# Split halves of twenty weight tiles: when they are made and stored, in a hybrid streaming-encoder kernel

## The chip, the cores and the metric

The kernel runs on the 8 cores of one Trainium2 chip. The metric is the device time in microseconds of the slowest core. A core has five engines with a queue of their own: TensorE (PE; its weight loads are PEld), VectorE (DVE), ScalarE (ACT), GpSimd (POOL) and SyncE (SP), which here issues every DMA. Engines meet at semaphores, and each executes its queue in order.

## The reference

One layer over 2048 rows of 1024 columns: h = RMSNorm(x), one wide input projection of h, three token mixers (a gated short convolution, an HGRN2 recurrence, a gated DeltaNet), a gated merge, an output projection, the residual and a last RMSNorm, all in float32.

```python
h = rmsnorm(x, norm_w[l])
proj = jnp.einsum('bsd,dc->bsc', h, w_in[l])
y_a = a_b * causal_dwconv(a_c * a_x, conv_a[l]) * silu(a_z)
o_b = hgrn2_chunked(qb, kb, vb, log_f)            # S = diag(f) S + k v^T
qkv = silu(causal_dwconv(concat([c_q, c_k, c_v]), conv_c[l]))
o_c = gated_delta_chunked(qc, kc, vc, log_a, beta) # S = a (I - beta k k^T) S + beta k v^T
merged = g0 * y_a + g1 * y_b + g2 * y_c
x = x + merged @ w_o
```

## The kernel before, in words

Each core owns 256 rows and computes both recurrences over all rows before them too, so that no core waits for another; rows that do not exist are zeros. A core works in three phases. The first, "states" (`plan_states`, L2309), runs over four blocks of 512 rows. The second and third ("own" and "end") do what is needed for the own rows alone. The change is in the first phase, in its first two blocks.

**A block.** Twenty weight tiles of 1024 x 128 are used per block: twelve "kv" tiles (keys and values of the DeltaNet), each by one unit of 24 matmuls with 512 columns, then four "f" tiles together and four "i" tiles together (HGRN2 gates and values), by four units each. Precise products come from three rounded ones: weight and row are each split in a high half (the value rounded) and a low half (the rest), and high x high, high x low and low x high are added. So a tile in use holds both halves: 1.05 MB in one of eight slots (`w_split`; slot n % 8).

**Weights.** The class `Units` (L77) lists units and, in `loads`, tiles in the order of use; load n of the first block is 0 to 19, of the second 20 to 39, and so on. In the first block the exact tile (0.52 MB) is loaded, ScalarE rounds it to the high half (`w_high`, L975) and GpSimd subtracts that from it for the low half (`w_low`, L1595); the pair is stored to a scratch in DRAM (`store_split`, L574) and the later three blocks load the pair from there (`weights`, L584). A load into a slot waits until the last unit on the slot's tile is done, and, by `wait_split_out` (L578), until the slot's store has landed; a first load from the scratch waits for that tile's store.

**The order.** A plan is written out ahead, one list per engine (`Plan`, L266). `Ring.load_free` puts a load on SyncE's list as soon as the unit ahead of it in the plan frees a slot, `Ring.split_some` (called twice per large unit) orders at most one split more than is due, among the loads planned by the call before, and `Ring.store_some` puts stores on SyncE's list one split behind. Large units have two halves; each half is a "gap" (40 per block). Behind each half stand the steps that tables assign to that gap: those of the DeltaNet windows (`window_steps`, 10 gaps per 128 rows), those falling due from earlier units (`finish_unit`), and `extra`, which holds the loads of the next block's rows (`rows_in`, L568, four DMAs of 0.52 MB), their squares on ScalarE and VectorE, and no more. The unit `sum` adds the squares up over the partitions; after it come rstd and eight scalings (`scale_h`, L1266).

**A kv unit behind its products.** ScalarE copies the bank into one of two buffers (`take_kv`, L1025), VectorE convolves into one of two others (`conv`, L1298, after the store from that buffer two units before has landed), ScalarE computes the sigmoid one unit later, GpSimd multiplies (`silu_kv`, L1605), SyncE stores (`store_kv`, L594). There are three product banks.

**A window** of the DeltaNet goes through DRAM on SyncE's queue: `blocks_out` (L629), `small_in` (L635), `small_out` (L641), `turned_in`, `inverse_in`. `clear_inverses` (L562) fills the inverse scratch with zeros by two DMAs of 0.52 MB, ahead of the first block; `small_out` of the first window and the first window's exponentials wait for it.

Of the kernel before, what the change touches and what calls it, by code (L numbers as in the profile page):

```python
# [32 lines left out]
SLOTS = 8  # L33
# [43 lines left out]
class Units:  # L77
# [5 lines left out]
    def __init__(self, dm):  # L83
        self.list, self.loads, self.last_use, self.no = [], [], [], {}
        self.phase_end, self.block_end = [], []
        for b in range(dm.blocks):
            if b == 0:
                self.add("sum", (0,))
            for t in range(dm.kv):
                self.add("kv", (b, t), [dm.tile["c_k"] + t])  # L90
                if t == 1 and b > 0:
                    self.sums(4 * b - 1)
                if t == 2 and b > 0:
                    self.add("hs", (4 * b - 1,))
                if t in (2, 4, 6):
                    self.add({2: "ba", 4: "ba_turn", 6: "decay"}[t], (b,))
                if t == 8 and b + 1 < dm.blocks:
                    self.add("sum", (b + 1,))
# [64 lines left out]

    def is_split(self, n):

        return self.once <= n < self.first_whole
# [111 lines left out]
class Ring:  # L278
# [14 lines left out]
    def store_some(self, plan, upto):  # L293

        for n in range(self.stored, min(upto, self.units.once)):
            plan.do("sp", "store_split", n)
        self.stored = max(self.stored, min(upto, self.units.once))
# [252 lines left out]
def loads(p, sp):  # L550
# [23 lines left out]
    def store_split(n):  # L574
        sp.wait_ge(S["w_low"], n + 1)
        sp.dma_start(D["split"][U.loads[n]], B["w_split"][:, :, n % SLOTS, :, :].bitcast(F32)).then_inc(S["split_out"][n % SLOTS], 16)

    def wait_split_out(n):  # L578

        for m in (n - SLOTS, n - U.once):  # L580
            if 0 <= m < U.once:
                sp.wait_ge(S["split_out"][m % SLOTS], 16 * (m // SLOTS + 1))

    def weights(n):  # L584
        if n >= SLOTS:
            sp.wait_ge(S["unit"], U.last_use[U.load_before(n)] + 1)
        wait_split_out(n)
# [106 lines left out]
def products(p, pe):  # L694
# [10 lines left out]
    def unit(u, part):  # L705
# [3 lines left out]
        if part == 0:  # L709
            if u >= BANKS:  # L710
                p.wait_taken(pe, u - BANKS)
            if U.whole(n) or U.is_split(n):
                p.wait_landed(pe, n, tiles)
            else:
                pe.wait_ge(S["w_low"], n + tiles)
            if kind == "kv" and args[1] == 0 and b > 0:
                p.wait_split(pe, b)
# [838 lines left out]
def pools(p, pool):  # L1556
# [38 lines left out]
    def w_low(n):  # L1595
        pool.wait_ge(S["w_high"], n + 1)
# [712 lines left out]
def plan_states(dm, units, ring):  # L2309
# [14 lines left out]
    do("sp", "clear_inverses")  # L2324
    gaps = 2 * (dm.kv + 8)
    windows, extra = place_windows(dm, gaps // 2, (-2, -1), gaps // 4), {}
    for b in range(1, dm.blocks):
        for g, steps in place_windows(dm, gaps * b, range(4 * (b - 1), 4 * b), gaps // 4).items():
            windows.setdefault(g, []).extend(steps)
    for b in range(dm.blocks):  # L2330
        at = gaps * b
        if b + 1 < dm.blocks:

            extra.setdefault(at + 1, []).append(("sp", "rows_in", b + 1))
            for k in range(dm.kt):
                steps = extra.setdefault(at + 6 + k, [])
# [153 lines left out]
```

## Time and profile before

| what | value |
|---|---|
| median of 3 runs (lowest, highest) | 1381.11 us (1380.9, 1389.78) |
| the profiled execution | 1381.31 us |
| its span, core 0 (slowest of 8) | 1379.5 us |
| spans of the other cores | 1360.2 to 1376.2 us |
| PE, DVE, ACT, POOL busy | 1182.3, 846.6, 488.2, 276.1 us |
| DMA, all queues | 218.75 MB, mean 159 GB/s |

The profile shows one execution on core 0. Times count from the span's start. "Busy" is the time in which an engine executes; idle time in front of an instruction is put down to what released it. A granted clock of 1.00 is 2.4 GHz for TensorE, half of it 1.2 GHz. In DMA rows the last number is the median time from issue to landing.

### The profile page before, as it was taken

The page shows a single profiled execution, that of the slowest core. Times are in us where ns is not written, and L with a number is a line of the kernel's source. Part 1 is how long each engine was busy: PE and PEld are TensorE (multiplying, and loading weights), DVE is VectorE, ACT ScalarE, POOL GpSimd, SP SyncE. Part 2 cuts the span into 40 slices and gives each one's busy share as a digit, 9 for nine tenths or more (in the row PEclk, how much of TensorE's full clock was granted, in tenths as well). Part 3 has the DMA queues.
Part 4 walks back from the last instruction along what each step waited for, and adds up shares of the span by engine and source line. Part 5 has one row for each costly group of instructions (what it writes and reads, how often), then busy time and mean ns, then how long its engine had stood idle before and what let it go on. Part 6 is the DMA issues. An engine that isn't in the chain of part 4 may idle for free. (4 is left out here: it accounts for less than half of the span.)

```text
span 1379.5 us, 18032 instructions; the slowest of 8 cores (1360.2 to 1379.5 us)
## 1 busy us (share of the span) xinstructions
PE 1182.3 (86%) x6230; PEld 962.7 (70%) x6230; DVE 846.6 (61%) x2299; ACT 488.2 (35%) x1284; POOL 276.1 (20%) x182
## 2 busy tenths in 40 slices
PE   3929487989969798997889999785999997999998
PEld 1717376768858677876777777674867885888883
DVE  6459866469778576787867568673744542444231
ACT  5334323345432335533324443222433313444100
POOL 3634531212212121221212222111010002100000
PEclk9968788989999899999989999797999999999999
DMA  7988416865611765551274554128456523544630
GB/s 255 282 247 233 130 41 184 279 194 158 191 45 41 262 225 157 174 163 42 89 266 144 165 179 125 47 86 274 126 163 193 153 86 129 179 130 142 223 113 30
DMA packets 185290, 218.75 MB, mean 159 GB/s; under 512 B 56944, under 2 KB 139760, under 8 KB 185200
## 3 DMA queue, kind: packets, MB, share of 16 engines
q1 hardware_dynamic: 185200, 217.61, 50.9%
q8 instruction: 50, 0.82, 0.2%
q14 instruction: 40, 0.33, 0.1%
HBM read 164.89 MB, written 52.69 MB: 158 GB/s over the span
## 5 line engine op out<-in xcount | busy, mean ns | idle before, releaser
L738 PE MATMUL proj<-kept_h_high,kept_w_split 128*128 128x512 f32 x768 | 274.0, 423 | 41.0 <-ACT states_craw L1035 17.8
L741 PE MATMUL proj<-kept_w_split,kept_h_high 128*128 128x512 f32 x512 | 182.9, 424 | 32.4 <-POOL kept_w_split L1598 20.0
L738 PEld LDWEIGHTS proj<-kept_h_high,kept_w_split 128*128 128x128 f32 x768 | 154.3, 201 | 80.3 <-ACT states_craw L1035 18.7
L724 PE MATMUL proj<-kept_xr,kept_w_whole 128*128 128x256 f32 (+1 forms) x768 | 181.1, 388 | 15.1 <-PEq L2378 15.1
L724 PEld LDWEIGHTS proj<-kept_xr,kept_w_whole 128*128 128x128 f32 x768 | 144.4, 194 | 34.5 <-issue 15.3
L738 PE MATMUL proj<-kept_h_low,kept_w_split 128*128 128x512 f32 x384 | 157.6, 410 | 0.0
L741 PEld LDWEIGHTS proj<-kept_w_split,kept_h_high 128*128 128x128 f32 x512 | 103.4, 202 | 56.2 <-issue 23.4
L1608 POOL TENSOR_TENSOR states_cv<-states_cv,states_craw 128x512 f32<-128x512 f32 x48 | 72.4, 1508 | 328.1 <-ACT states_craw L1043 328.1
L1285 DVE SCALAR_TENSOR_TENSOR states_cv<-states_craw,kept_cols,states_cv 128x256 f32<-128x256 f32 x288 | 132.8, 527 | 0.0
L1282 DVE TENSOR_SCALAR states_cv<-states_craw,kept_cols 128x256 f32<-128x256 f32 x96 | 42.0, 478 | 113.4 <-DMA kv_scratch<-states_cv 102.9
L741 PE MATMUL proj<-kept_w_split,kept_h_low 128*128 128x512 f32 x256 | 105.6, 412 | 0.0
L738 PEld LDWEIGHTS proj<-kept_h_low,kept_w_split 128*128 128x128 f32 x384 | 77.7, 202 | 15.1 <-issue 0.7
L1628 POOL TENSOR_TENSOR windows_dec<-windows_dec,kept_causal 128x1024 f32<-128x1024 f32 x16 | 38.1, 2380 | 232.7 <-ACT windows_dec L1131 232.7
L1146 ACT ACTIVATE windows_W<-G 128x256 f32<-128x256 f32 (+1 forms) x96 | 36.1, 382 | 121.0 <-PE G L889 96.0
L889 PEld LDWEIGHTS G<-windows_TT,windows_ak 128*128 128x128 f32 x512 | 63.7, 197 | 16.3 <-issue 12.1
L889 PE MATMUL G<-windows_TT,windows_ak 128*128 128x64 f32 x512 | 63.5, 278 | 12.1 <-ACT windows_dec L1131 10.5
L914 PE MATMUL G<-windows_vt,windows_R 128*128 128x128 f32 x256 | 38.0, 312 | 29.3 <-DVE windows_R L1461 29.3
L1623 POOL TENSOR_TENSOR windows_la<-kept_causal,windows_la_parts 128x1024 fp32r<-128x1024 f32 x32 | 60.8, 1921 | 0.0
L914 PEld LDWEIGHTS G<-windows_vt,windows_R 128*128 128x128 f32 x256 | 36.9, 225 | 32.1 <-issue 31.3
L741 PEld LDWEIGHTS proj<-kept_w_split,kept_h_low 128*128 128x128 f32 x256 | 52.2, 204 | 9.7
L1425 DVE TENSOR_TENSOR windows_part<-windows_X,windows_XI 64x14 f32<-64x14 f32 (+6 forms) x224 | 47.4, 212 | 17.3 <-ACT windows_XI L1177 11.2
L1477 DVE SCALAR_TENSOR_TENSOR windows_S<-windows_S,windows_col,N 128x128 f32<-128x128 f32 x120 | 32.3, 341 | 41.5 <-PE N L942 41.5
(269 smaller groups left out, 2106.5 us busy)
## 6 DMA issues: line engine op xcount, KB each, us to landing
kept_w_split<-split_scratch SPq DMA_DIRECT2D x60, 1024.0 KB, 8.0
kept_w_whole<-w_tiles SPq DMA_DIRECT2D x84, 512.0 KB, 4.5
split_scratch<-kept_w_split SPq DMA_DIRECT2D x20, 1024.0 KB, 11.4
kv_scratch<-states_cv SPq DMA_DIRECT2D x48, 256.0 KB, 5.5
kept_w_exact<-w_tiles SPq DMA_DIRECT2D x20, 512.0 KB, 12.7
kept_xr<-x_turned SPq DMA_DIRECT2D x16, 512.0 KB, 14.6
blocks_scratch<-windows_ak SPq DMA_DIRECT2D x16, 512.0 KB, 3.4
windows_vin<-kv_scratch SPq DMA_DIRECT2D x16, 512.0 KB, 6.9
```

The lines of the kernel that those rows point to most:

```text
L724: x = mm(p.result(u)[:, 0:cols.stop - cols.start], w[:, at, k, :], h[:, k, cols], start=(k == 0), stop=(k == KT - 1))
L738: x = mm(p.result(u)[:, 0:cols.stop - cols.start], w[:, s, k, :], h[:, k, cols], start=start, stop=stop)
L741: x = mm(p.result(u)[:], h[:, k, at:at + P], w[:, s:s + 4, k, :], start=start, stop=stop)
L889: x = mm(G[g][:, h % 4, 0:P // 2].rearrange("p (a b) -> p a b", b=b), ak[:, h, :], free_ap(TT[:, h, :], 0, [[2 * b, P // (2 * b)], [1, b]] ...
L914: x = mm(G[g][:, h % 4, :], B["R"][:, h, :], B["vt"][:, h, :], start=True, stop=True)
L1146: fn(four(B["W"], g)[rows], G[g][rows, :, 0:P // 2], ACT.Copy).then_inc(S["w_ready"], 1)
L1282: x = ts(out[:, cut], src(i * half, half), w, None, ALU.mult)
L1285: x = stt(out[:, cut], src(i * half + j, half), w, out[:, cut], ALU.mult, ALU.add)
L1425: tt(part[:, 0:j, 0:n], free_ap(X[:], j, [[SUB, j], [0, n]]), free_ap(XI[:], j * SUB + j + 1, [[0, j], [1, n]]), ALU.mult).then_inc(S["x_s ...
L1608: tt(cv, cv, B["craw"][:, q % 2, 0:BLK], ALU.mult).then_inc(S["silued_kv"], 1)
L1623: x = tt(B["la"][:, i, :, :], over_heads(B["causal"][:], V), free_ap(B["la_parts"][:, i, v, :].bitcast(F32), 0, [[1, V], [0, P]]), ALU.mult)
L1628: tt(B["dec"][:], B["dec"][:], over_heads(B["causal"][:], V), ALU.mult).then_inc(S["dmask"], 1)
```

## The change

Tiles of the first block at even places (0, 2, ... 18 in the block's order) are split and stored in the first block as before. Those at odd places are split in the first block for use there and not stored; in the second block they are loaded exact again, split again, and stored then. `is_split(n)` says whether load n comes from the scratch, `is_stored(n)` whether it is stored; counts of the low halves and of a slot's stores replace n + 1. Next rows' loads in the first block move from its second half-unit (gap 1) to its seventh (gap 6), with their squares 5 gaps later, and the unit `sum` from behind kv unit 8 to behind kv unit 10. The clear of the inverse scratch moves from ahead of the first block to gap 12. The second to fourth blocks keep their places for rows and sums.

```diff
--- before.py
+++ after.py
@@ -94,7 +94,7 @@
                     self.add("hs", (4 * b - 1,))
                 if t in (2, 4, 6):
                     self.add({2: "ba", 4: "ba_turn", 6: "decay"}[t], (b,))
-                if t == 8 and b + 1 < dm.blocks:
+                if t == (10 if b == 0 else 8) and b + 1 < dm.blocks:
                     self.add("sum", (b + 1,))
 
             f, i = (self.load([dm.tile[name] + j for j in range(4)]) for name in ("b_f", "b_i"))
@@ -161,9 +161,21 @@
     def end_phase(self):
         self.phase_end.append(len(self.list))
 
+    def is_stored(self, n):
+
+        return n < self.first_whole and n // self.once == n % self.once % 2
+
     def is_split(self, n):
 
-        return self.once <= n < self.first_whole
+        return n < self.first_whole and n // self.once > n % self.once % 2
+
+    def splits_upto(self, n):
+
+        return sum(1 for m in range(n + 1) if not self.is_split(m))
+
+    def stores_upto(self, n):
+
+        return sum(1 for m in range(n + 1) if self.is_stored(m) and m % SLOTS == n % SLOTS)
 
     def whole(self, n):
 
@@ -292,9 +304,10 @@
 
     def store_some(self, plan, upto):
 
-        for n in range(self.stored, min(upto, self.units.once)):
-            plan.do("sp", "store_split", n)
-        self.stored = max(self.stored, min(upto, self.units.once))
+        for n in range(self.stored, upto):
+            if self.units.is_stored(n):
+                plan.do("sp", "store_split", n)
+        self.stored = max(self.stored, upto)
 
     def split_some(self, plan, u):
 
@@ -572,19 +585,21 @@
             sp.dma_start(B["xr"][:, 2 * j:2 * j + 2, :], io["x_turned"][b, :, 2 * j:2 * j + 2, :]).then_inc(S["x_in_h"][j], 16)
 
     def store_split(n):
-        sp.wait_ge(S["w_low"], n + 1)
+        sp.wait_ge(S["w_low"], U.splits_upto(n))
         sp.dma_start(D["split"][U.loads[n]], B["w_split"][:, :, n % SLOTS, :, :].bitcast(F32)).then_inc(S["split_out"][n % SLOTS], 16)
 
     def wait_split_out(n):
 
-        for m in (n - SLOTS, n - U.once):
-            if 0 <= m < U.once:
-                sp.wait_ge(S["split_out"][m % SLOTS], 16 * (m // SLOTS + 1))
+        if U.is_stored(U.load_before(n)):
+            sp.wait_ge(S["split_out"][U.load_before(n) % SLOTS], 16 * U.stores_upto(U.load_before(n)))
+        if U.is_split(n):
+            m = n % U.once + n % U.once % 2 * U.once
+            sp.wait_ge(S["split_out"][m % SLOTS], 16 * U.stores_upto(m))
 
     def weights(n):
         if n >= SLOTS:
             sp.wait_ge(S["unit"], U.last_use[U.load_before(n)] + 1)
-        wait_split_out(n)
+            wait_split_out(n)
         if U.is_split(n):
             sp.dma_start(B["w_split"][:, :, n % SLOTS, :, :].bitcast(F32), D["split"][U.loads[n]]).then_inc(S["w_in"][n % SLOTS], 16)
         else:
@@ -709,10 +724,9 @@
         if part == 0:
             if u >= BANKS:
                 p.wait_taken(pe, u - BANKS)
-            if U.whole(n) or U.is_split(n):
-                p.wait_landed(pe, n, tiles)
-            else:
-                pe.wait_ge(S["w_low"], n + tiles)
+            p.wait_landed(pe, n, tiles)
+            if not all(U.whole(m) or U.is_split(m) for m in range(n, n + tiles)):
+                pe.wait_ge(S["w_low"], U.splits_upto(n + tiles - 1))
             if kind == "kv" and args[1] == 0 and b > 0:
                 p.wait_split(pe, b)
         s = n % SLOTS
@@ -1593,7 +1607,7 @@
         tt(B["w_ba_low"][:], B["w_ba"][:], B["w_ba_high"][:].bitcast(F32), ALU.subtract).then_inc(S["ba_w"], 1)
 
     def w_low(n):
-        pool.wait_ge(S["w_high"], n + 1)
+        pool.wait_ge(S["w_high"], U.splits_upto(n))
         low = B["w_split"][:, 1, n % SLOTS, :, :]
         tt(low, B["w_exact"][:, 1, n % SLOTS, :, :], B["w_split"][:, 0, n % SLOTS, :, :].bitcast(F32), ALU.subtract).then_inc(S["w_low"], 1)
 
@@ -2321,19 +2335,20 @@
             do("dve", "add_square", 0, k)
     do("dve", "bounds_begin")
     ring.load_free(plan, 0)
-    do("sp", "clear_inverses")
     gaps = 2 * (dm.kv + 8)
     windows, extra = place_windows(dm, gaps // 2, (-2, -1), gaps // 4), {}
     for b in range(1, dm.blocks):
         for g, steps in place_windows(dm, gaps * b, range(4 * (b - 1), 4 * b), gaps // 4).items():
             windows.setdefault(g, []).extend(steps)
+    extra[12] = [("sp", "clear_inverses")]
     for b in range(dm.blocks):
         at = gaps * b
         if b + 1 < dm.blocks:
 
-            extra.setdefault(at + 1, []).append(("sp", "rows_in", b + 1))
+            begin_at = at + (6 if b == 0 else 1)
+            extra.setdefault(begin_at, []).append(("sp", "rows_in", b + 1))
             for k in range(dm.kt):
-                steps = extra.setdefault(at + 6 + k, [])
+                steps = extra.setdefault(begin_at + 5 + k, [])
                 steps.append(("act", "square_h", b + 1, k))
                 if k > 0:
                     steps.append(("dve", "add_square", b + 1, k))
```

## Rows read from the trace of the kernel before

**Rows 1.** Cores: span and mean granted TensorE clock, slowest core of eight.

```profile
core 0: 1379.5 us, clock 0.929
```

**Rows 2.** Stretches: length; PE, PEld, DVE, ACT, POOL busy; PEclk; DMA share; GB/s.

```profile
33.00:104.00 71.00, 42.11 (x172) 31.33 (x172) 35.52 (x66) 28.80 (x57) 35.87 (x18) 0.81 0.91 260
104.00:146.00 42.00, 36.97 (x152) 29.96 (x152) 39.10 (x64) 20.01 (x42) 22.58 (x11) 0.91 0.85 225
...
234.00:300.00 66.00, 61.78 (x344) 49.65 (x345) 33.97 (x114) 24.49 (x70) 13.11 (x8) 0.95 0.78 237
300.00:365.00 65.00, 61.96 (x352) 52.42 (x351) 54.49 (x164) 31.11 (x86) 17.46 (x10) 0.95 0.51 166
```

**Rows 3.** Waits, 0 to 220 us: total us, times, longest (last: SyncE's queue).

```profile
DVE states_cv L1282 <- DMA kv_scratch<-states_cv: 35.8, 5, 19.9
...
PE proj L741 <- POOL kept_w_split L1598: 20.0, 1, 20.0
...
PE proj L738 <- ACT states_craw L1035: 17.3, 1, 17.3
...
PE proj L779 <- issue: 12.5, 1, 12.5
...
SPq L576 <- POOL kept_w_split L1598: 57.7, 14, 12.6
```

**Rows 4.** DMA issues, 0 to 100 us (first two) and 107 to 143 us (last).

```profile
split_scratch<-kept_w_split SPq DMA_DIRECT2D x12, 1024.0 KB, 16.1
...
kv_scratch<-states_cv SPq DMA_DIRECT2D x4, 256.0 KB, 14.7
...
kv_scratch<-states_cv SPq DMA_DIRECT2D x4, 256.0 KB, 5.4
```

**Rows 5.** Timeline of VectorE: start, us, instruction, idle before and its releaser.

```profile
127.56 1.63 DVE L1282 TENSOR_SCALAR states_cv<-states_craw,kept_cols 128x256 f32<-128x256 f32 x2 [2.15 <-DMA kv_scratch<-states_cv]
129.11 4.60 DVE L1285 SCALAR_TENSOR_TENSOR states_cv<-states_craw,kept_cols,states_cv 128x256 f32<-128x256 f32 x6
...
134.04 1.40 DVE L1271 SCALAR_TENSOR_TENSOR kept_xr<-kept_xr,kept_cols,states_acc 128x512 f32<-128x512 f32 x2
...
135.89 2.45 DVE L1285 SCALAR_TENSOR_TENSOR states_cv<-states_craw,kept_cols,states_cv 128x256 f32<-128x256 f32 x6
```

**Rows 6.** Timeline of GpSimd, one subtraction for a low half.

```profile
129.68 2.56 POOL L1598 TENSOR_TENSOR kept_w_split<-kept_w_exact,kept_w_split 128x1024 fp32r<-128x1024 f32 x1 [0.90 <-ACT kept_w_split L977]
```

**Rows 7.** Timeline of ScalarE: kv copies of first, seventh, twelfth unit, second block; inverse.

```profile
33.03 0.58 ACT L1035 ACTIVATE states_craw<-proj 128x512 f32<-128x512 f32 x1
...
104.04 0.59 ACT L1035 ACTIVATE states_craw<-proj 128x512 f32<-128x512 f32 x1
...
145.67 0.59 ACT L1035 ACTIVATE states_craw<-proj 128x512 f32<-128x512 f32 x1
...
243.92 0.59 ACT L1035 ACTIVATE states_craw<-proj 128x512 f32<-128x512 f32 x1
...
380.64 0.42 ACT L1177 ACTIVATE windows_XI<-windows_X 64x256 f32<-64x256 f32 x1 [7.11 <-DVE windows_X L1412]
```

**Rows 8.** Two lines of the code: duration in ns, min/median/max, first and last start.

```profile
L1598 POOL TENSOR_TENSOR kept_w_split<-kept_w_exact,kept_w_split x20: 2338/2402/2853, 14.8 to 160.8; 128x1024 fp32r<-128x1024 f32 x20
...
L977 ACT ACTIVATE kept_w_split<-kept_w_exact x20: 1039/1046/1063, 13.6 to 152.9; 128x1024 fp32r<-128x1024 f32 x20
```

**Rows 9.** Waits of SyncE's queue, 236 to 402 us: total us, times, longest.

```profile
SPq L639 <- DMA blocks_scratch<-windows_ak: 23.4, 3, 17.3
```

**Rows 10.** Timeline of TensorE, second block, three starts after a wait.

```profile
282.89 0.80 PE L738 MATMUL proj<-kept_h_high,kept_w_split 128*128 128x512 f32 x1 [3.20 <-DVE kept_SH L1377]
...
377.54 0.47 PE L741 MATMUL proj<-kept_w_split,kept_h_high 128*128 128x512 f32 x1 [0.54 <-DMA kept_w_split<-split_scratch]
...
401.95 2.26 PE L914 MATMUL G<-windows_vt,windows_R 128*128 128x128 f32 x9 [8.70 <-DVE windows_R L1461]
```

**Rows 11.** Timeline of SyncE's queue: load of the second block's last tile.

```profile
370.37 0.53 SPq L589 DMA_DIRECT2D kept_w_split<-split_scratch  x1
```

## The prediction

> **What bounds the kernel now.** I read first the spans of the cores: core 0 is the slowest with 1379.5 us [rows 1]. Then the busy times by stretch [rows 2]. From 300 to 365 us TensorE is busy 62.0 of 65 us: in the second block, and by its like in the later ones, the products are the bound, and another engine counts only where TensorE waits for it. The first block is different. From 33 to 104 us TensorE works 42.1 of 71 us, while the DMA engines are busy 91% of the time at 260 GB/s.
>
> The waits of the first 220 us say what it stood for [rows 3]: 17.3 us for ScalarE's copy out of a product bank, 12.5 us ahead of the decay products, 20.0 us for the low half of a weight tile. Behind the first stands a chain: VectorE's convolution writes one of two buffers, and waits until the store of that buffer two units before has landed, 35.8 us in five waits; with it wait the sigmoid, the copy and the bank. These kv stores take 14.7 us to land in the first 100 us, beside twelve stores of split halves that take 16.1 us each; from 107 to 143 us the same kv store lands in 5.4 us [rows 4]. SyncE itself stands 57.7 us in fourteen waits for low halves before it may issue their stores [rows 3]. So the first block's projections are late because of DMA traffic, and the split halves are the largest part of it.
>
> One more limit lies close behind. From 104 to 146 us VectorE is busy 39.1 of 42 us [rows 2], and its convolution is stretched: six multiply-adds take 2.45 us undisturbed, and 4.60 us while GpSimd computes a low half [rows 5, 6].
>
> **First block: the stores.** Ten of the twenty stores of 1.05 MB leave it (10.5 MB). I go by the pace of the units. ScalarE's copies of the first seven kv units begin at 33.03 to 104.04 us: six intervals of 11.8 us. The next five, to 145.67 us, take 41.6 us, 8.3 us each [rows 7]. In that later part the kv stores land fast and VectorE hardly pauses, so 8.3 us is the pace that VectorE and GpSimd allow as they get in each other's way; the twenty splits of this block stay, so the pace stays too. Six intervals at 8.3 us are 49.8 us instead of 71.0: 21.2 us gained. In the later part a wait of 2.15 us for a kv store [rows 5] goes as well: 23.3 us.
>
> Against that by bytes: 260 GB/s over 71.0 us is 18.5 MB. Some five and a half stores (5.8 MB) leave this stretch, and the clear of the inverse scratch (1.05 MB) comes into it: 13.7 MB. At 260 / 0.91 = 286 GB/s, all engines busy, that needs 48 us. The two limits lie together, so a little queueing remains, and I take off 1.3 us. **Term one: −22 us.** Bounds: no gain beyond TensorE's three waits of 17.3, 12.5 and 20.0 us, 49.8 us in all; and if the 3.1 MB of rows and clear, which now run in the middle of the stretch, cost their whole 11 us there, and queueing as much again as I took off, 10 us.
>
> **First block: what is moved.** Next rows' four loads go 5 half-units later in SyncE's queue, behind further weight loads and stores and ahead of the second kv store; squares, the sum unit and the scaling follow. The scaling is eight operations of 0.70 us on VectorE [rows 5], 5.6 us. They now stand behind the eleventh convolution, six of them (4.2 us) stood ahead of it: the last split, which waits on ScalarE behind that convolution's sigmoid, gains up to 4.2 us of queue, and the first forget gates after it lose as much. I count 0; bounds −4 and +5. The clear's two DMAs leave the queue ahead of the first store and come back at the seventh unit; their result is first needed by the window exponentials near the end of the projections, so nothing waits for it, and its bytes are in the sum above. The 20.0 us wait for the low half of tile 19 stays: its load waits for the twelfth unit, and ScalarE and GpSimd reach it behind the eleventh unit's sigmoid and silu. It moves with the units.
>
> **Second block: what is added.** Ten odd tiles come in exact (0.52 MB instead of 1.05) and are split and stored there: 5.2 MB of loads less, 10.5 MB of stores more, ten copies on ScalarE (1.04 us each) and ten subtractions on GpSimd (2.40 us each) [rows 8]. The two engines are busy 31.1 and 17.5 of 65 us there [rows 2], so their own 10 and 24 us are covered. Three prices are left.
>
> (a) VectorE. One low half cost the convolution 4.60 − 2.45 = 2.15 us [rows 5]; ten cost 21.5 us if each hits a busy VectorE that TensorE is waiting for, nothing if each falls into a pause. VectorE pauses 32 of 66 us from 234 to 300, and 10.5 of 65 from 300 to 365; TensorE is the bound in both [rows 2]. I take 4 us, a fifth, since the waits of TensorE for VectorE are short there. The Trainium skill (SBUF — State Buffer, "Who interferes with whom") calls the port pair of the two engines an exclusive lock: whoever comes second is blocked for the whole instruction. The trace agrees nearly, 2.15 us lost to a subtraction of 2.56 us [rows 6]; by the whole lock the upper end would be 24 us and the fifth 5 us.
>
> (b) The start of the block. There SyncE waits 17.3 us until the window's blocks have landed [rows 9], behind eight weight loads and the rows, and TensorE later waits 3.20 us for VectorE at 282.89 us [rows 10], which I lay to it. Three new stores against four halved loads put 1 to 2 MB more in front, 4 to 7 us at 286 GB/s; passed on at 3.2 of 17.3 it is 1 us, in full 7. I take 2; bounds 0 and 7.
>
> (c) The last tile of the block. Its 1.05 MB load is issued at 370.37 us [rows 11], and the unit that needs it starts at 377.54 us after a wait of 0.54 us for it [rows 10]. Now ScalarE's copy comes in order behind the copy of the inverse, 380.64 + 0.42 us [rows 7]; with 1.04 and 2.40 us the half is there at 384.5 us, 7 us late. But TensorE stands 8.70 us until 401.95 us [rows 10] for VectorE's last level of the inverse, and VectorE is until then at the forget gates of a unit already done. The delay fits into that: 0, and 7 if that cover is gone.
>
> Each new store makes SyncE wait for a low half, with the window's hops queued behind it. The stores are planned a half-unit or more behind their splits, and the next load of such a slot some five units later, so I count 0 here and price it as a rival. **Term two: 4 + 2 + 0 = +6 us**, bounds 0 and 35.5 (21.5 + 7 + 7).
>
> **The sum.** The profiled execution took 1381.31 us, 1.8 us around its span of 1379.5, and is 0.2 us above the median of 1381.11. Span 1379.5 − 22 + 6 = 1363.5, with 1.8 us around it 1365.3 us.
>
> **Rival one: DMA was nearly all of it.** The 8.3 us pace itself still holds late landings. Then the waits of 17.3 and 12.5 us go entirely and that of 20.0 us shrinks to about 13, as SyncE no longer stands for odd tiles: −37 us, with +6: 1350 us. For it speaks that TensorE's share in the first part is low at 91% DMA [rows 2]; against it that VectorE was in use 93% (39.1 of 42) in the later part.
>
> **Rival two: the wait changes place.** VectorE is in use 54.5 of 65 us from 300 to 365 us [rows 2]. If seven of the ten splits fall where it has no pause for them, they cost 7 × 2.15 = 15 us on the path; with 2 us from the start of the block −22 + 17 = −5: 1376 us. For it: an engine in use 84% has little room for what also holds it; against it: it waits on others there, and TensorE does not wait on it for long but once.
>
> **Rival three: slower.** SyncE becomes the place. A store that stands for its low half also holds the hops of the window (blocks out, small in, inverse out and in), which go through the same queue. Ten waits of 57.7 / 14 = 4.1 us [rows 3] are 41 us; if all come through to TensorE, −22 + 41 = +19: 1400 us. It is slower from the point where 22 of the 41 us come through. For it: the 17.3 us that SyncE stands in one such hop already; against it: low halves in the second block are not late from loads, and the split is ordered ahead of its store.
>
> **How the numbers follow.** A measurement of this kernel can tell about 1%, 13.8 us, from no change. Chances: forecast 0.45, rival one 0.22, rival two 0.25, rival three 0.08. The forecast's own range is 1354 to 1376 (its first term half as large or half as large again); 0.27 of its 0.45 lies under 1367.3. Faster by over 1%: 0.27 + 0.22 = 0.49. Slower by over 1%: most of rival three, 0.07. Within: 0.44. The range runs from 1349, just under rival one, to 1388, past rival two and short of rival three; outside lie rival three and about 0.1 beyond the edges.
>
> **What would show it.** Right: the twelfth kv copy near 123 us instead of 145.67, and the second block's first copy near 222 instead of 243.92 us [rows 7]; the waits of 17.3 and 12.5 us mostly gone; VectorE's wait for kv stores in the first block under 15 us instead of 35.8; the second block 4 to 8 us longer, with more convolutions of 4.6 us; third and fourth block unchanged. Wrong in term one: kv intervals still near 11 us early, or near 6. Wrong in term two: new TensorE waits for low halves in the second block, over 20 us of SyncE waiting there for low halves, or the 8.70 us wait grown.

## The result, and the profile after

The changed kernel takes 1390.75 us (median of 19 runs) against 1383.52 us of the kernel before (19 runs): a ratio of 1.0054, with a 95% interval of 1.0036 to 1.0071. The forecast was 1365.3 us, so it missed by more than the whole gain that it named, in sign as well, and the time lies above the upper end of 1388 us. Some executions of any of these kernels run longer while some cores show a lower granted clock: the ratios leave them out, and of the profiles behind the tables below, that of e1 has such cores only after its third block, that of e2 two of them in its second (248 and 250 us; the other six 236.8).

I cut the span into blocks: from the span's start to ScalarE's copy of the second block's first kv unit, from there to the third block's, and from there to the fourth's. The mean over the eight cores is steadier than one core:

| mean of 8 cores, us | first block | second block | third block | copy of the twelfth kv unit |
|---|---|---|---|---|
| before | 241.1 | 237.9 | 236.7 | 145.3 |
| after | 229.3 | 258.2 | 238.3 | 132.7 |
| difference | −11.8 | +20.3 | +1.6 | −12.6 |

The third block has the same work in both, so some 2 us are what such a length differs by anyway. The question is therefore double: why the first block gained half of the 22 us, and why the second lost three times the 6 us.

The spans of the cores, of the changed kernel (the slowest is core 6; the rows below are of core 0, as they were of before):

```profile
core 0: 1377.5 us, clock 0.930
...
core 6: 1391.9 us, clock 0.928
```

The copies of the kv units on ScalarE, of the changed kernel (first, seventh and twelfth unit, then the first of the second and of the third block), to read against [rows 7]:

```profile
32.51 0.58 ACT L1049 ACTIVATE states_craw<-proj 128x512 f32<-128x512 f32 x1
...
93.24 0.59 ACT L1049 ACTIVATE states_craw<-proj 128x512 f32<-128x512 f32 x1
...
134.09 0.59 ACT L1049 ACTIVATE states_craw<-proj 128x512 f32<-128x512 f32 x1
...
231.39 0.59 ACT L1049 ACTIVATE states_craw<-proj 128x512 f32<-128x512 f32 x1
...
492.42 0.59 ACT L1049 ACTIVATE states_craw<-proj 128x512 f32<-128x512 f32 x1
```

The six early intervals take 60.7 us here instead of 71.0, and 49.8 was forecast. The busy times of four stretches of the changed kernel, columns as in [rows 2]:

```profile
33.00:104.00 71.00, 56.50 (x225) 43.15 (x226) 49.51 (x79) 31.12 (x61) 42.52 (x20) 0.86 0.81 209
104.00:134.00 30.00, 21.95 (x90) 17.08 (x89) 29.48 (x52) 16.99 (x32) 13.52 (x8) 0.89 0.62 163
...
227.00:300.00 73.00, 60.83 (x346) 49.27 (x344) 47.33 (x128) 30.50 (x81) 23.11 (x13) 0.93 0.79 237
300.00:365.00 65.00, 60.43 (x330) 51.25 (x330) 54.96 (x134) 31.44 (x79) 23.47 (x13) 0.89 0.51 157
```

From 33 to 104 us TensorE is busy 56.5 us instead of 42.1 and the DMA share is 0.81 instead of 0.91. Then VectorE is busy 29.48 of 30 us: there the first block is held by that engine, as it was before (39.10 of 42 us [rows 2]), and the last five intervals hardly changed. The waits of the changed kernel up to 226 us, and the one of SyncE's queue, to read against [rows 3]:

```profile
PE proj L768 <- DVE states_acc L1278: 21.4, 2, 13.4
...
DVE states_cv L1296 <- DMA kv_scratch<-states_cv: 20.7, 5, 11.4
...
PE proj L752 <- ACT states_craw L1049: 10.6, 1, 10.6
...
PE proj L755 <- POOL kept_w_split L1612: 9.9, 1, 9.9
...
SPq L589 <- POOL kept_w_split L1612: 34.2, 10, 8.3
```

TensorE's waits of 17.3, 12.5 and 20.0 us became 10.6, 2.8 and 9.9. But of its 21.4 us for VectorE's sums of squares (L768), 8.05 us are new: they stand in front of the unit `sum` at 123.40 us, and its other wait of 13.4 us has its like in before (13.5 us). The six multiply-adds of VectorE's convolution are stretched more than before. Before, in the first block and then in the second (count, busy us, mean ns):

```profile
L1285 DVE SCALAR_TENSOR_TENSOR states_cv<-states_craw,kept_cols,states_cv 128x256 f32<-128x256 f32 x72 | 40.1, 622 | 0.0
...
L1285 DVE SCALAR_TENSOR_TENSOR states_cv<-states_craw,kept_cols,states_cv 128x256 f32<-128x256 f32 x72 | 29.5, 477 | 0.0
```

After, in the same two blocks, each with the subtractions on GpSimd:

```profile
L1299 DVE SCALAR_TENSOR_TENSOR states_cv<-states_craw,kept_cols,states_cv 128x256 f32<-128x256 f32 x72 | 55.9, 841 | 0.0
L1612 POOL TENSOR_TENSOR kept_w_split<-kept_w_exact,kept_w_split 128x1024 fp32r<-128x1024 f32 x22 | 54.8, 2503 | 24.9 <-ACT kept_w_split L991 24.8
...
L1299 DVE SCALAR_TENSOR_TENSOR states_cv<-states_craw,kept_cols,states_cv 128x256 f32<-128x256 f32 x72 | 40.1, 623 | 0.0
L1612 POOL TENSOR_TENSOR kept_w_split<-kept_w_exact,kept_w_split 128x1024 fp32r<-128x1024 f32 x8 | 19.2, 2395 | 19.5 <-ACT kept_w_split L991 19.4
```

The same 72 instructions cost 15.8 us more in the first block and 10.6 us more in the second (three of the second block's ten subtractions start before its first copy, on this core, and count in the first row; one of them runs across the border and counts in both). In the timeline of VectorE of the changed kernel one sees both kinds and two waits:

```profile
76.80 0.62 DVE L1296 TENSOR_SCALAR states_cv<-states_craw,kept_cols 128x256 f32<-128x256 f32 x2 [11.40 <-DMA kv_scratch<-states_cv]
...
108.00 5.64 DVE L1299 SCALAR_TENSOR_TENSOR states_cv<-states_craw,kept_cols,states_cv 128x256 f32<-128x256 f32 x6
...
233.40 4.58 DVE L1299 SCALAR_TENSOR_TENSOR states_cv<-states_craw,kept_cols,states_cv 128x256 f32<-128x256 f32 x6
...
241.64 2.46 DVE L1299 SCALAR_TENSOR_TENSOR states_cv<-states_craw,kept_cols,states_cv 128x256 f32<-128x256 f32 x6
...
258.95 1.53 DVE L1439 TENSOR_TENSOR windows_part<-windows_X,windows_XI 64x14 f32<-64x14 f32 x1 [4.12 <-ACT windows_XI L1191]
...
265.47 0.19 DVE L1439 TENSOR_TENSOR windows_part<-windows_X,windows_XI 64x36 f32<-64x36 f32 x1
```

The convolution at 108.00 us takes 5.64 us, while GpSimd first multiplies (109.33 us, 1.49 long) and then subtracts (110.80 us, 2.56 long); that at 241.64, with GpSimd idle, takes 2.46. The small step of the inverse takes 1.53 us at 258.95, again beside work of GpSimd, and 0.19 at 265.47, on a wider tile.

The second block's new places are two. The timeline of ScalarE around 257 us, of the changed kernel:

```profile
256.96 1.06 ACT L991 ACTIVATE kept_w_split<-kept_w_exact 128x1024 fp32r<-128x1024 f32 x1 [12.10 <-DMA kept_w_exact<-w_tiles]
...
257.98 0.65 ACT L1160 ACTIVATE windows_W<-G 128x256 f32<-128x256 f32 x2
```

And that of TensorE there:

```profile
258.41 1.86 PE L917 MATMUL G<-windows_R,windows_W 128*64 128x64 f32 x15 [6.86 <-ACT windows_W L1160]
```

ScalarE stands 12.10 us for an exact tile that has not landed. Behind it in its order stand the copies of the window, and TensorE waits 6.86 us for them, VectorE 4.12. The waits of the changed kernel from 226 to 490 us:

```profile
ACT kept_w_split L991 <- DMA kept_w_exact<-w_tiles: 13.1, 2, 12.1
...
PE G L928 <- DVE windows_R L1475: 8.6, 2, 4.3
PE G L917 <- ACT windows_W L1160: 6.9, 1, 6.9
...
PE proj L755 <- POOL kept_w_split L1612: 6.2, 1, 6.2
...
SPq L589 <- POOL kept_w_split L1612: 11.3, 4, 4.6
```

The 6.2 us are the last tile's low half, at 387.94 us; the 8.70 us wait of [rows 10] is among those of L928 and has at most 4.3 us left. SyncE stands only 11.3 us for low halves. In the mean over the cores, TensorE's pauses of more than 0.9 us in the second block grew from 21.5 to 37.2 us, by 15.7 of the 20.3 us. By what ended them, three waits make up nearly all of that: 7.7 us for the window's copies on ScalarE (none before); 7.1 us for the last low half, while the 8.7 us behind it shrank to 4.4; and 4.3 us, on every core, for VectorE at the inverse of an earlier window (L928 again; a wait of 2.1 us on one core alone before). Its time at the granted clock of 1.2 GHz there grew from 35.4 to 51.6 us, and slower products are what I lay the other some 5 us to; no run here separates that.

### The profile page after: what moved, and what is told of

Same layout as the page of the kernel before. It is cut to its first block and busy times, and to the rows that moved or that the text cites. A ratio compares the mean times of both kernels' runs of the same rounds, so it can differ in the third digit from the quotient of the medians.

```text
span 1391.9 us, 18107 instructions; the slowest of 8 cores (1368.2 to 1391.9 us)
## 1 busy us (share of the span) xinstructions
PE 1195.1 (86%) x6230; PEld 972.4 (70%) x6230; DVE 883.4 (63%) x2299; ACT 498.3 (36%) x1294; POOL 298.6 (21%) x192
## 5 line engine op out<-in xcount | busy, mean ns | idle before, releaser
L752 PE MATMUL proj<-kept_h_high,kept_w_split 128*128 128x512 f32 x768 | 272.6, 421 | 30.4 <-ACT states_craw L1049 11.2
L755 PE MATMUL proj<-kept_w_split,kept_h_high 128*128 128x512 f32 x512 | 187.3, 433 | 26.6 <-POOL kept_w_split L1612 15.1
L1299 DVE SCALAR_TENSOR_TENSOR states_cv<-states_craw,kept_cols,states_cv 128x256 f32<-128x256 f32 x288 | 162.9, 631 | 0.0
L755 PEld LDWEIGHTS proj<-kept_w_split,kept_h_high 128*128 128x128 f32 x512 | 106.2, 207 | 51.7 <-issue 17.7
L1622 POOL TENSOR_TENSOR states_cv<-states_cv,states_craw 128x512 f32<-128x512 f32 x48 | 69.6, 1450 | 298.6 <-ACT states_craw L1057 298.6
L1296 DVE TENSOR_SCALAR states_cv<-states_craw,kept_cols 128x256 f32<-128x256 f32 x96 | 42.1, 479 | 101.4 <-DMA kv_scratch<-states_cv 93.0
L1612 POOL TENSOR_TENSOR kept_w_split<-kept_w_exact,kept_w_split 128x1024 fp32r<-128x1024 f32 x30 | 74.0, 2475 | 56.1 <-ACT kept_w_split L991 55.9
L903 PEld LDWEIGHTS G<-windows_TT,windows_ak 128*128 128x128 f32 x512 | 66.7, 205 | 22.2 <-issue 16.6
L903 PE MATMUL G<-windows_TT,windows_ak 128*128 128x64 f32 x512 | 66.5, 286 | 18.1 <-ACT windows_dec L1145 15.1
L928 PE MATMUL G<-windows_vt,windows_R 128*128 128x128 f32 x256 | 39.3, 318 | 29.5 <-DVE windows_R L1475 29.5
L1439 DVE TENSOR_TENSOR windows_part<-windows_X,windows_XI 64x14 f32<-64x14 f32 (+6 forms) x224 | 52.0, 232 | 19.4 <-ACT windows_XI L1191 13.4
L928 PEld LDWEIGHTS G<-windows_vt,windows_R 128*128 128x128 f32 x256 | 37.7, 230 | 32.9 <-issue 32.2
```

What stands on the lines that cost most here:

```text
L752: x = mm(p.result(u)[:, 0:cols.stop - cols.start], w[:, s, k, :], h[:, k, cols], start=start, stop=stop)
L755: x = mm(p.result(u)[:], h[:, k, at:at + P], w[:, s:s + 4, k, :], start=start, stop=stop)
L903: x = mm(G[g][:, h % 4, 0:P // 2].rearrange("p (a b) -> p a b", b=b), ak[:, h, :], free_ap(TT[:, h, :], 0, [[2 * b, P // (2 * b)], [1, b]] ...
L928: x = mm(G[g][:, h % 4, :], B["R"][:, h, :], B["vt"][:, h, :], start=True, stop=True)
L1296: x = ts(out[:, cut], src(i * half, half), w, None, ALU.mult)
L1299: x = stt(out[:, cut], src(i * half + j, half), w, out[:, cut], ALU.mult, ALU.add)
```

## The experiments

Eleven kernels ran, each with its row in this table (mean of eight cores, us, by the same copies); four of them were timed often enough for a ratio, which stands with them, and the block lengths of all are from one execution each.

| run | first block | second block | third block |
|---|---|---|---|
| e1 spread alone | 230.1 | 260.8 | 239.8 |
| e2 moves alone | 238.6 | 239.8 | 239.7 |
| e3 no stores in the second block | 230.8 | 249.5 | 240.0 |
| e5 no subtractions in the second block | 229.5 | 249.4 | 235.8 |
| e6 neither | 227.5 | 236.8 | 238.2 |
| e7 all twenty stored in the second block | 228.1 | 271.4 | 239.7 |
| e8 splits ordered later | 228.0 | 253.3 | 236.6 |
| e9 after, no subtractions in the first block | 216.9 | 260.3 | 237.1 |
| e10 before, no subtractions in the first block | 226.6 | 239.4 | 236.8 |
| e11 moves, low halves on VectorE | 242.4 | 238.2 | 237.5 |
| e12 six tiles late, splits later | 230.4 | 251.2 | 237.4 |

The first block is the same program in after, e3, e5, e6 and e8, but for the two or three splits of the second block that fall into its end: 227.5 to 230.8 us, so again some 3 us are no difference.

**e1, the spread without the moves.** From after; rows, `sum` and clear go back to their places.

```diff
-                if t == (10 if b == 0 else 8) and b + 1 < dm.blocks:
+                if t == 8 and b + 1 < dm.blocks:
+    do("sp", "clear_inverses")
-    extra[12] = [("sp", "clear_inverses")]
-            begin_at = at + (6 if b == 0 else 1)
+            begin_at = at + 1
```

> The change without its moves: next rows at gap 1, the sum behind unit 8, the clear ahead of the first block; stores spread as in the change. Means over the 8 cores from the profiles: second block's first kv copy at 241.1 us before and 229.3 us after the change; length of the second block 237.9 us before and 258.2 us after. Theory A (the four row loads, moved ahead of the second kv store, hold that store back, 11.4 us of VectorE's wait in the first block): without the moves the first block ends 3 to 6 us earlier still, near 225 us. Theory B (the moves help, since rows and clear crowd the start): it ends later, 233 to 238 us. Both: the second block stays at 255 to 260 us.

The ratio to before, 1.0135 (0.992 to 1.0351), decides nothing; the blocks do: 230.1 and 260.8 us, as after. Both effects come with the spread alone.

**e2, the moves without the spread.** From before, with the change's places of rows, `sum` and clear alone.

```diff
-                if t == 8 and b + 1 < dm.blocks:
+                if t == (10 if b == 0 else 8) and b + 1 < dm.blocks:
-    do("sp", "clear_inverses")
+    extra[12] = [("sp", "clear_inverses")]
+            begin_at = at + (6 if b == 0 else 1)
```

> The kernel before with the moves alone: rows at gap 6, sum behind unit 10, clear at gap 12; all twenty pairs stored in the first block. Theory A: the first block ends where it did or later, 241 to 247 us. Theory B: it ends 3 to 8 us earlier, 233 to 238 us. Both: the second block stays at 238 us, so the time is within 0.5% of before by A and 0.3 to 0.6% under it by B.

238.6 us for the first block, 2.5 below before, and 239.8 for the second: hardly out of the scatter. The ratio, 1.0116 (1.0002 to 1.0229), shows no gain. The moves are worth about nothing, as counted.

**e3, no stores in the second block.** From after. The odd tiles are loaded exact and split there as in after, but not stored; the third and fourth block load their even neighbour's pair, the same bytes.

```diff
-        return n < self.first_whole and n // self.once == n % self.once % 2
+        return n < self.once and n % 2 == 0
-            m = n % U.once + n % U.once % 2 * U.once
+            m = n % U.once - n % U.once % 2
...
```

> The change without the ten stores of the second block: the odd tiles are split there and not stored, and the third and fourth block load the even neighbour's pair in their place. This leaves out 10.5 MB of DMA and the SyncE waits for low halves in the second block, and keeps all ten splits. Theory C (traffic: the stores at the start of the second block hold back the exact tile for which ScalarE stands 12.1 us, and the window's blocks): the second block shortens from 258 us to 241 to 247 us. Theory D (port: the ten subtractions hold up VectorE): it stays at 253 to 258 us. First block 229 us by both.

The second block takes 249.5 us: ten stores cost 8.7. In the waits from 226 to 490 us ScalarE's standing for exact tiles shrinks to this, and TensorE's wait for the window copies (6.9 us; 7.7 in the mean over the cores) is gone, while that for the last low half stays (6.2 us). So the stores' price here is nearly that one wait:

```profile
ACT kept_w_split L991 <- DMA kept_w_exact<-w_tiles: 4.9, 2, 2.9
```

**e5, no subtractions in the second block.** From after; GpSimd fills those low halves with zeros instead of subtracting, and everything else stays.

```diff
     def w_low(n):
         pool.wait_ge(S["w_high"], U.splits_upto(n))
         low = B["w_split"][:, 1, n % SLOTS, :, :]
+        if n >= U.once:
+            pool.memset(low.bitcast(F32), 0.0).then_inc(S["w_low"], 1)
+            return
```

> The change with the ten low halves of the second block filled with zeros by GpSimd instead of subtracted (the subtraction is left out there; a fill reads nothing). All loads, stores, waits and ScalarE copies stay. Means over 8 cores. If the subtractions hold up VectorE for the 11.6 us that stayed when the stores were left out (249.5 against 237.9 us), the second block goes from 258.2 to 246 to 250 us. If instead ScalarE's copies and the exact tiles' landings cost them, it stays at 255 to 258 us.

249.4 us: ten subtractions cost 8.8. ScalarE still stands 11.2 us at one exact tile, and TensorE still waits 8.2 us for the window's copies (mean of the cores). Its waits for VectorE at the windows' inverse shrink from 8.7 to 4.1 us, that for the last low half from 7.1 to 5.4. The convolution of the second block is back at 29.5 us on core 0, as it was without any split there:

```profile
L1299 DVE SCALAR_TENSOR_TENSOR states_cv<-states_craw,kept_cols,states_cv 128x256 f32<-128x256 f32 x72 | 29.5, 476 | 0.0
```

**e6, neither.** Both edits together (the work left out is that of e3 and of e5).

```diff
+        return n < self.once and n % 2 == 0
...
+        if n >= U.once:
+            pool.memset(low.bitcast(F32), 0.0).then_inc(S["w_low"], 1)
+            return
```

> Neither the stores nor the subtractions of the second block (third and fourth block load the even neighbour's pair; the low halves are filled with zeros). What is left of the addition: ten exact loads in place of pairs and ten ScalarE copies. Port theory: second block at 238 to 241 us, as before the change. ScalarE theory (in-order copies waiting for landings): 246 to 250 us.

236.8 us, as before the change. So the ten exact loads (fewer bytes than pairs), the ten copies on ScalarE and the fills together cost nothing that shows, and the stores and the subtractions are all of it: 8.7 and 8.8 us when one of the two is taken away, 12.6 and 12.7 us when the other is already gone.

**e7, all twenty tiles stored in the second block.** The first block stores no split at all.

```diff
-        return n < self.first_whole and n // self.once == n % self.once % 2
+        return n < self.first_whole and n // self.once == 1
...
```

> All twenty tiles split twice and stored in the second block: no split store in the first block, twenty splits and stores in the second. If split stores still bind the first block after the change, it ends 6 to 11 us earlier again (218 to 223 us); if VectorE and GpSimd bind it, it ends at 226 to 230 us. Second block: if the price is by the tile, 237.9 + 2 x 20.3 = 278 us; if only the burst at its start counts, under 268 us.

The first block takes 228.1 us, no less than with ten stores, though its twelfth kv copy comes at 126.8 instead of 132.7 us. The DMA share from 33 to 104 us is now 0.56 and VectorE is in use 59.36 of 71 us; below it, two of the waits up to 220 us:

```profile
33.00:104.00 71.00, 61.56 (x255) 47.63 (x256) 59.36 (x94) 35.20 (x67) 45.02 (x22) 0.93 0.56 126
...
DVE states_cv L1296 <- DMA kv_scratch<-states_cv: 11.7, 6, 7.3
...
PE proj L752 <- ACT states_craw L1049: 2.5, 1, 2.5
```

The ten stores that after keeps did still bind the early units: without them the six early intervals take 52.9 us instead of 59.4, and TensorE's wait for ScalarE's copy 2.5 us instead of 10.6. It is not the convolution: that of the first six units takes 22.1 us here and 22.2 us in after on core 0, whose six intervals are 53.3 and 60.7 us. The gain of 5.9 us is lost behind the twelfth copy, where the block takes 101.3 instead of 96.6 us. Five splits of the second block fall in there instead of two or three; that they are the cause is not shown. The second block pays 33.5 us for twenty tiles, not twice 20.3.

**e8, splits ordered later in the second block.** From after; a split there is ordered six calls behind its load instead of one, so that ScalarE meets it when the tile has landed.

```diff
...
-        upto = min(us.first_whole, max(needed, min(self.settled, self.split + SPLITS)))
+        old = self.settled if self.split < us.once else self.older[0]
+        upto = min(us.first_whole, max(needed, min(old, self.split + SPLITS)))
...
+        self.older = self.older[1:] + [self.loaded]
```

> The change with the second block's splits ordered three units later, so that ScalarE reaches them when their exact tile has landed. If ScalarE standing for a landing (12.1 us for the fourth odd tile on core 0) is the place where the stores' traffic costs time, the second block shortens from 258.2 to 249 to 253 us, and ScalarE's wait for exact tiles falls under 3 us. If the traffic costs through the window's own hops, it stays at 256 to 259 us.

253.3 us: 4.9 of the 20.3 come back. ScalarE's standing and the 6.9 us of TensorE are gone. The subtractions and stores come later too, so this is not the price of the standing alone; the last tile's low half, for one, is now later, by the waits of TensorE from 226 to 490 us:

```profile
PE proj L759 <- POOL kept_w_split L1616: 12.6, 1, 12.6
```

**e9 and e10, no subtractions in the first block.** From after and from before; the fill of e5, for the first block's tiles.

```diff
+        if n < U.once:
+            pool.memset(low.bitcast(F32), 0.0).then_inc(S["w_low"], 1)
+            return
```

> The change with the twenty subtractions of the first block left out (zeros filled instead); loads, stores, copies and waits stay. If GpSimd's subtractions and VectorE's convolutions in each other's way bind the first block after the change, it ends well under 229 us: 12 to 20 us earlier, 209 to 217 us. If traffic or ScalarE binds it, it ends at 224 to 229 us.

> The kernel before with the same subtractions left out and all twenty pairs stored in the first block. If traffic alone bound the first block before the change, it ends at 238 to 241 us, as with them. If the two limits add up, 225 to 232 us.

The subtractions cost 14.5 us in before (241.1 to 226.6) and 12.4 us in after (229.3 to 216.9); taking ten stores away gains 11.8 us with them and 9.7 us without them. Over the block the two limits nearly add. By parts of the block it looks different (mean of 8 cores, us):

| run | six early intervals | next five | from the twelfth kv copy to the second block's first |
|---|---|---|---|
| before | 70.1 | 42.4 | 95.8 |
| e10 before, no subtractions | 67.3 | 35.3 | 91.1 |
| after | 59.4 | 40.9 | 96.6 |
| e9 after, no subtractions | 52.3 | 35.1 | 96.5 |
| e7 no stores | 52.9 | 40.7 | 101.3 |

In the early units, where stores held VectorE, the subtractions cost 2.8 us before the change and 7.1 us after it; after, e3, e5, e6 and e8, which share these units, lie between 58.4 and 59.4 us there. The convolution of the first block, after with fills, then before with fills:

```profile
L1299 DVE SCALAR_TENSOR_TENSOR states_cv<-states_craw,kept_cols,states_cv 128x256 f32<-128x256 f32 x72 | 33.6, 533 | 0.0
```

```profile
L1285 DVE SCALAR_TENSOR_TENSOR states_cv<-states_craw,kept_cols,states_cv 128x256 f32<-128x256 f32 x72 | 31.6, 509 | 0.0
```

Against 55.9 and 40.1 us with the subtractions, they stretch the convolution by 22.3 us in after and by 8.5 us in before (22.7 and 10.8 in the mean over the cores).

**e11, the low halves on VectorE.** From e2; of the twenty subtractions the first five stay on GpSimd, fifteen go to VectorE, so that GpSimd reads less beside the convolution.

```diff
-                plan.do("pool", "w_low", n)
+                plan.do("pool" if n < 5 else "dve", "w_low", n)
...
```

> A version meant to be faster: the kernel before with the moves of the change, and with the subtractions from the sixth tile on made by VectorE in its own order (fifteen of about 1.2 us) instead of by GpSimd. If the port costs VectorE about 2.1 us per subtraction in the first block, that block ends 5 to 12 us earlier than 241.1 us and the ratio to before is 0.991 to 0.997. If VectorE then stands for ScalarE's copies and their landings, it ends at 240 us or later.

A first block of 242.4 us and a ratio of 0.9982 (0.9911 to 1.0052): no gain. The fifteen take 20.3 us on VectorE, and TensorE waits 14.1 us for one of them; VectorE's waits for kv stores (34.4 us) are those of before.

**e12, six tiles late.** From e8; only six odd tiles among the twelve kv tiles are stored in the second block.

```diff
+    def late(self, n):
+        return n % 2 if n % self.once < 12 else 0
...
-        return n < self.first_whole and n // self.once == n % self.once % 2
+        return n < self.first_whole and n // self.once == self.late(n)
...
```

> The change with only the six odd kv tiles split and stored in the second block (f and i tiles are all stored in the first, where DMA is light behind the projections), and with the second block's splits ordered three units later. First block 229 to 232 us by both theories. If the price in the second block goes by the tile, 237.9 + 0.6 x 20.3 - 5 = 245 us, and the ratio to before is 0.995 to 1.000; if the start of the block carries it, 250 to 254 us and 0.999 to 1.004.

The first block keeps the gain (230.4 us), the second still costs 13.3 us more than before, nearly what ten tiles cost in e8 (15.4), so the price does not go by the tile; and the ratio is 0.9976 (0.9908 to 1.0044): as before, within its interval. No version tried is shown to beat the kernel before.

## Why the prediction was wrong, point by point

**What bounds the first block: right, and half of the story.** Fewer stores shortened the waits named. VectorE's wait for kv stores fell from 35.8 to 20.7 us (under 15 was forecast), and the twelfth copy came 12.6 us earlier.

**Term one, −22 us; measured −11.8.** The step that failed is "Six intervals at 8.3 us are 49.8 us". By the mean over the cores they took 59.4 us (70.1 before), 9.9 each; the next five went from 42.4 to 40.9 us. Two terms under that step were wrong. The first is "a little queueing remains", taken at 1.3 us: e7, without the ten stores that stayed, takes 52.9 us, so these still held 6.5 us. The second is "the twenty splits of this block stay, so the pace stays too", which took the cost of a split to be fixed: in the six intervals the subtractions cost 2.8 us in before (e10) and 7.1 us in after (e9), 4.3 us more. Together that is 10.8 us for the 9.6 us that were missing, so the two overlap a little. That the waits for stores had covered the subtractions until then, and no longer do, is how I read the second. Over the whole block their price did not grow (14.5 and 12.4 us), and the convolution's longer stretch is not the stores' leaving alone: in the mean over the cores the convolution takes 43.4 us in before and 55.6 us in after, and already 50.8 us with the moves alone (e2), 49.3 us with the spread alone (e1).

**The moves, 0: right in the sum.** e2 has −2.5 us; e1 ends the block within 0.8 us of after. They were not without effect: the sum unit's new wait of 8.05 us is theirs (7.31 us on core 0 of e2, none in e1), and VectorE's waits for kv stores in the first block are 13.0 us in e1 and 19.2 us in after (mean of the cores). What the moves gain against these, no run here singles out.

**Term two (a), VectorE, 4 us; measured 8.8 to 12.7 (e5 and e6).** The mechanism was the right one, its size was off. The price of one was right: 4.58 − 2.46 = 2.12 us in the second block. Wrong was "I take 4 us, a fifth". A fifth is near what before pays in its first block, by e10: 8.5 us for subtractions of 47.1 us, 0.18, in a block where VectorE stood long for stores. In the second block of after the convolution lost 10.6 us to eight subtractions of 19.2 us, 0.55, and in its first block 22.3 us to nineteen of 48.0 us, 0.46. And "the waits of TensorE for VectorE are short there" did not keep it off the path: 4.6 us of the 8.8 that e5 gains are TensorE's waits for VectorE at the windows' inverse, and 1.7 us its wait for the last low half; where the rest lies is not shown. The Trainium skill (SBUF — State Buffer, "Who interferes with whom") says that a VectorE instruction with two SBUF inputs contends with a GpSimd instruction that reads SBUF, not with one that only writes there. These runs agree: with fills in place of subtractions the convolution of the second block takes 29.5 us (e5), the same as in before, which splits nothing there.

**Term two (b), the start of the block, 2 us, at most 7; measured 8.7 to 12.6 (e3 and e6), beyond its bound.** I had priced the place that was late in before, SyncE's hop to the window's blocks. The new wait is another: ScalarE's copy of an exact tile, in order, for a landing. The sentence "their own 10 and 24 us are covered" counted the work of ScalarE and not its standing: 12.10 us with the window's copies behind it. e6 shows ScalarE's work covered indeed; e3 shows the standing to be the stores' doing, and nearly all of their price of 8.7 us to be TensorE's wait behind it (7.7 us in the mean, gone in e3). e8 gets 4.9 us back, and the last tile's wait then takes 12.6 instead of 6.2 us. Where the stores cost 12.6 us, with the subtractions already out, their price beyond that wait stays open.

**Term two (c), the last tile, 0: about right.** The half was 6.17 us late, and the 8.70 us wait behind it shrank to 4.27, a net of 1.7 us on this core; in the mean over the cores 7.1 us late, with 8.7 shrinking to 4.4, a net of 2.8 us.

**The rivals.** Rival one, 37 us from ten stores, fell with the result and with e7 and e9: without any split store the twelfth kv copy came 18.5 us earlier than in before, and leaving out the subtractions took 12.3 us more off that of after. Rival two named the mechanism of (a) at 15 us, nearer than the forecast's 4, but gave the stores 2 us. Rival three had the sign and not the place: SyncE stood 11.3 us in four waits for low halves where it had 41 in ten. The slower outcome came from (a) and (b) together beside a gain of half the size; the upper bound of 35.5 us for the second block stood in the working, but the range ended short of it.

Net: −11.8 + 20.3 = +8.5 us by blocks; the mean span of the profiled runs rose by 8.7 us, and the ratio says +0.54%, 7.5 us.

## What to carry to other kernels

When a stall is taken away, do not carry over the price of the work that ran beside it: measure or bound that price where nothing covers it. Here the subtractions' price in the early units went from 2.8 to 7.1 us when half the stores had gone. And do not take the pace of a stretch after the queue for that of the stretch in it: half the stores still held the early units by 6.5 us. When work with a load in front is moved into a stretch bound by another engine, price the standing of each in-order engine for the landing, and what is queued behind it, apart from the busy time. Ten stores and ten subtractions cost 8.7 to 12.7 us each in a block where every engine but TensorE showed room by its share of busy time, and six late tiles cost nearly what ten did.

## What the hardware showed that I had not expected

- Nearly the same amount of GpSimd's subtracting stretched VectorE's convolution very differently: in the first block, 47.1 us of it cost 8.5 us in before, and 48.0 us of it cost 22.3 us in after (nineteen subtractions each). The instructions are the same; when they run is what differs.
- A fill of 0.96 us on GpSimd (128 x 1024; 955 ns in the mean of e5) costs the convolution nothing (29.5 us with eight fills in the block, 29.5 without), where a subtraction of the same tile, met by the convolution, cost 2.12 us.
- One kv store issued behind four loads of rows (issued from 55.19 us on, the store at 61.19) still held VectorE until 76.80 us, though the median landing of kv stores in the first 100 us fell from 14.7 to 6.3 us.
- Pauses and the lower clock came together: 15.7 us more of TensorE's pauses in the second block, and 16.2 us more of its time at a granted clock of 1.2 GHz.
